# A two-layer decoder step on eight cores: attention jobs in periods of two, and three loads moved into the last half-pass

**Profile.** The page is one execution under the profiler, slowest core; times in us unless marked ns, Lnnn a source line. Parts: engine busy times, 40 slices in busy tenths (PEclk is TensorE's granted clock), DMA queues, the critical chain, the costliest instruction groups (busy, mean ns, idle before and its releaser), DMA issues.

```text
span 2682.4 us, 58262 instructions; the slowest of 8 cores (2664.8 to 2682.4 us)
## 1 busy us (share of the span) xinstructions
PE 2461.4 (92%) x20298; PEld 1315.2 (49%) x20298; DVE 1178.2 (44%) x2186; ACT 1195.5 (45%) x2237; POOL 787.2 (29%) x873
## 2 busy tenths in 40 slices
PE   5859999999999999999989967999898899999898
PEld 1535554555555555555555533444453345555443
DVE  1454644554446446455454452322226632332233
ACT  2665454454554544545545532454212235544422
POOL 2233332332233233322422424233104311222133
PEclk9879999999999999999999988999999999999899
DMA  9644245243443452453332547565402330331433
GB/s 234 131 142 73 61 79 76 61 105 43 80 92 41 92 75 64 81 78 76 89 40 72 114 86 134 153 192 185 52 1 25 43 50 1 68 64 30 102 132 129
DMA packets 357340, 231.00 MB, mean 86 GB/s; under 512 B 190598, under 2 KB 329998, under 8 KB 355003
## 3 DMA queue, kind: packets, MB, share of 16 engines
q1 hardware_dynamic: 242628, 184.56, 24.0%
q0 software_dynamic: 114432, 42.71, 17.2%
HBM read 205.70 MB, written 64.46 MB: 101 GB/s over the span
## 4 chain that ended last, share of the span: by engine, by line
PE 68%; DVE 9%; issue 7%; ACT 4%; DMA 4%; SPq 3%; POOL 3%; another core or an unknown queue 0%; DVEq 0%; PEld 0%; ACTq 0%; PEldq 0%; POOLq 0%
PE pair L502 18%; PE pair L740 7%; PE pair L516 5%; PE pair L1811 4%; PE pair L2561 4%; PE pair L2210 4%; PE pair L1941 3%; DVE pair L963 3%; PE pair L613 3%; PE pair L587 2%; PE pair L2203 2%; PE pair L2217 2%; PE pair L550 2%; SPq L1345 2%; DVE tconv L984 1%
## 5 line engine op out<-in xcount | busy, mean ns | idle before, releaser
L963 DVE SCALAR_TENSOR_TENSOR pair<-T,pair 128x512 f32<-128x512 bf16 x704 | 453.0, 690 | 374.8 <-PE pair L587 355.6
L817 ACT ACTIVATE pT<-pair 128x1024 bf16<-128x1024 f32 x352 | 360.6, 1024 | 534.3 <-DVE pair L963 523.8
L502 PE MATMUL pair<-hT,w 128*128 128x512 bf16 x2048 | 489.5, 383 | 26.8 <-ACT V L797 10.7
L502 PEld LDWEIGHTS pair<-hT,w 128*128 128x128 bf16 x2048 | 183.6, 98 | 241.6 <-issue 49.8
L516 PE MATMUL pair<-w,hT 128*128 128x256 bf16 x2048 | 248.9, 276 | 8.8 <-DVE tconv L988 3.4
L740 PE MATMUL pair<-hT,yt 128*128 128x512 bf16 x1024 | 228.1, 383 | 8.1 <-DMA yt<-Ysc 7.6
L502 PE MATMUL pair<-hT,wg 128*128 128x512 bf16 x1024 | 230.4, 382 | 0.0
L516 PEld LDWEIGHTS pair<-w,hT 128*128 128x128 bf16 x2048 | 193.6, 99 | 45.5 <-issue 15.0
L613 PE MATMUL pair<-pT,V 128*64 128x64 bf16 (+3 forms) x3328 | 144.5, 215 | 38.1 <-ACT pT L817 22.5
L740 PEld LDWEIGHTS pair<-hT,yt 128*128 128x128 bf16 x1024 | 99.1, 98 | 130.5 <-issue 15.4
L502 PEld LDWEIGHTS pair<-hT,wg 128*128 128x128 bf16 x1024 | 97.7, 98 | 123.7 <-issue 14.0
(11 more groups left out here) (296 smaller groups left out, 3705.6 us busy)
## 6 DMA issues: line engine op xcount, KB each, us to landing
V<-VN SPq DMA_DIRECT2D x32, 512.0 KB, 5.9
yt<-Ysc SPq DMA_DIRECT2D x16, 1024.0 KB, 5.7
xbuf<-xp SPq DMA_DIRECT2D x32, 512.0 KB, 5.4
V<-xp SPq DMA_DIRECT2D x24, 512.0 KB, 8.3
w<-w_in_e POOLq DMA_DIRECT2D x48, 256.0 KB, 9.0
awq<-ada_w_o SPq DMA_DIRECT2D x24, 512.0 KB, 5.2
awp<-ada_w_e SPq DMA_DIRECT2D x4, 2048.0 KB, 12.7
VN<-V SPq DMA_DIRECT2D x16, 512.0 KB, 3.4
```

The costliest lines, as they stand in the source:

```text
L502: i = e.matmul(p[:, :], lhsT=W[:, k, c0:c0 + 128], rhs=hT[:, k, t0:t0 + 512], start=k == 0, stop=k == 7)
L817: e.activation(out=l.pT[J % 3].rearrange("p h n -> p (h n)"), in_=pair[J % 2][:, :], func=AF.Exp).then_inc(*l.exp.up(J))
L963: i = e.scalar_tensor_tensor(out=v, in0=t, scalar=float(SLOPES[2 * g + hh] * DIL[kind[1]]), in1=v, op0=ALU.mult, op1=ALU.add)
```

**Starting point.**

- median of the runs: 2661.06 us
- the profiled execution: 2683.91 us, span 2682.4 us
- TensorE busy (PE): 2461.4 us, 92%
- ScalarE, VectorE, GpSimd busy: 1195.5, 1178.2, 787.2 us
- PE busy in 300 to 350, 900 to 950, 1300 to 1350 us: 49.06, 49.16, 49.42 of 50 us
- PE busy in 1550 to 1600 and 1650 to 1700 us: 34.75 and 34.87 of 50 us, clock 0.79 and 0.83
- bias (L963, VectorE): 704 x 690 ns, two for a job
- exponential (L817, ScalarE): 352 x 1024 ns, one for a job
- `final` on ScalarE (L825, L827): 0.63 and 0.63 us
- issue of the columns shT, gsc (L1686, L1687) on the sync queue: 1.73 and 4.34 us

**Reference program.**

```python
DIL_PATTERNS = ((128, 1), (512, 4), (2048, 16))
def dilated_attn_prompt(q, k, v, slopes):
    for w, d in DIL_PATTERNS:            # blocks of nk = w // d keys, with the block before
        ...
        s = jnp.einsum('bnirhd,bnjrhd->bnrhij', qs, kk)
        bias = -slopes[:, None, None] * (dist * d).astype(jnp.float32)
        s = jnp.where(valid[None, :, None, None], s + bias, -jnp.inf)
        ...                              # softmax; outputs of the patterns merged by their sums
def even_layer(x, c, g, aw, ab, w_in, cw, cb, w_out, conv_prev, buf_k, buf_v):
    shift, scale, gate = adaln(c, aw, ab)
    h = rmsnorm(x, g) * (1 + scale) + shift
    bg, cg, xv, ga, q, k, v, gb = split_cols(h @ w_in, ...)
    y_a, conv_new = short_conv(bg, cg, xv, cw, cb, conv_prev)
    y_a = y_a * jax.nn.silu(ga)
    o = dilated_attn_prompt(q, k, v, slopes)
    y_b = o.reshape(Bn, L, W_B).astype(x.dtype) * jax.nn.silu(gb)
    out = jnp.concatenate([y_a, y_b], axis=-1) @ w_out
    return x + gate * out, ...
```

**Modification.** In the half-passes jobs are now taken in periods of two: both jobs' scores, then the weighing of the two jobs of the period before, then the units of both slots. ScalarE and VectorE follow the same order: two exponentials (or biases), a normalisation that is due, the units. In the last half-pass the sync engine now loads the modulation columns of layer 1 (after slot 2) and the first x tile of the output stage (slot 6), whose buffers are moved to memory that is free by then; the output stage's first eviction waits for the columns alone, and the tables of layer 1 are waited for later.

```diff
-    def pvs_at(h, s):
-        out = []
-        for x in (s - 2, s - 1):
-            if 0 <= x < njobs(h):
-                late_one = job_of(h, x)[2] and x > 0
-                if (x == s - 2) == late_one:
-                    out.append(x)
-        return out
+    def pvs_at(h, p2):
+        n, k = njobs(h), len(tiles_of(h))
+        def at(x):
+            return x // 2 + (2 if x % 2 and x % k == 0 else 1)
+        return [x for x in range(n) if at(x) == p2]
+
+    def final_at(h, p2):
+        k = len(tiles_of(h))
+        return [r4 for r4 in range(4) if k * (r4 + 1) - 1 in pvs_at(h, p2)]
...
# l_pe (TensorE)
-            for s in range(n + 1):
-                if s < n:
-                    scores(h, s)
-                    for u in units_at(h, s):
-                        unit(h, u)
+            for p2 in range(n // 2 + 1):
+                if 2 * p2 < n:
+                    scores(h, 2 * p2)
+                    scores(h, 2 * p2 + 1)
                 elif h < NH - 1:
                     proj(h + 1, "ga", 0)
                     proj(h + 1, "ga", 1)
-                for x in pvs_at(h, s):
+                for x in pvs_at(h, p2):
                     weigh(h, x)
-                if h % 2 and s in TAIL:
-                    tail(h // 2, TAIL[s])
-                if (h, s) in PIECES:
-                    piece(PIECES.index((h, s)))
+                for s in (2 * p2, 2 * p2 + 1):
+                    if s < n:
+                        for u in units_at(h, s):
+                            unit(h, u)
+                    if h % 2 and s in TAIL:
+                        tail(h // 2, TAIL[s])
+                    if (h, s) in PIECES:
+                        piece(PIECES.index((h, s)))
...
# l_act (ScalarE); l_dve has the same with bias in place of expo
-            for s in range(n + 1):
-                if s >= k + 1 and (s - 1) % k == 0:
-                    final(4 * h + (s - 1) // k - 1)
-                if s < n:
-                    expo(h, s)
-                    for u in units_at(h, s):
-                        unit(h, u)
-                if h % 2 and s in TAIL:
-                    tail(h // 2, TAIL[s])
-            final(4 * h + 3)
+            for p2 in range(n // 2 + 1):
+                if 2 * p2 < n:
+                    expo(h, 2 * p2)
+                    expo(h, 2 * p2 + 1)
+                for r4 in final_at(h, p2):
+                    final(4 * h + r4)
+                for s in (2 * p2, 2 * p2 + 1):
+                    if s < n:
+                        for u in units_at(h, s):
+                            unit(h, u)
+                    if h % 2 and s in TAIL:
+                        tail(h // 2, TAIL[s])
...
# l_sp (sync engine)
+                if h == NH - 1 and s == 2:
+                    e.wait_ge(*mods_out.at(23))
+                    for a, t in ((0, shT), (1, gsc)):
+                        e.dma_start(out=t[:, 1, :], in_=MODS[1, a, NS].rearrange("(j p) -> p j", p=128), allow_slow_non_contiguous=True).then_inc(*later_in.up("columns", 16))
...
+                    for b in range(2):
+                        e.wait_ge(*l.kvo_out[b].at((h, 6 + b)))
+                    e.dma_start(out=o0.n.xbuf[0], in_=xrow[0, 0]).then_inc(*o0.n.x_in[0].up(0, 16))
...
# o0: buffers, first eviction, sync engine
+    kvo_off = m_off + 6144 + 4 * 4096 + 1280
+    assert A.off <= kvo_off
+    A.off = kvo_off
     o0.n.xbuf = [A.alloc("xbuf", [D], F32) for _ in range(3)]
...
             if pr == 0:
-                e.wait_ge(*later_in.at())
+                e.wait_ge(*later_in.at("columns"))
...
-        ld_x(0)
+        ld_x(1)
         ld_y(2)
-        ld_x(1)
-        e.dma_start(out=shT[:, 1, :], in_=MODS[1, 0, NS].rearrange("(j p) -> p j", p=128), allow_slow_non_contiguous=True).then_inc(*later_in.up(None, 16))
-        e.dma_start(out=gsc[:, 1, :], in_=MODS[1, 1, NS].rearrange("(j p) -> p j", p=128), allow_slow_non_contiguous=True).then_inc(*later_in.up(None, 16))
+        e.wait_ge(*later_in.at("columns"))
         for k in later:
             e.dma_start(out=later[k], in_=C[k]).then_inc(*later_in.up(None, 16))
         ld_x(2)
...
     def s_act(e):
+        e.wait_ge(*later_in.at())
```

More of the change, by code:

```diff
@@ L889, in l_act @@
             n = njobs(h)
-            k = len(tiles_of(h))
-            for s in range(n + 1):
-                if s >= k + 1 and (s - 1) % k == 0:
-                    final(4 * h + (s - 1) // k - 1)
-                if s < n:
-                    expo(h, s)
-                    for u in units_at(h, s):
-                        unit(h, u)
-                if h % 2 and s in TAIL:
-                    tail(h // 2, TAIL[s])
-            final(4 * h + 3)
+            for p2 in range(n // 2 + 1):
[10 more added lines that the diff above has]
+                        tail(h // 2, TAIL[s])
             if h % 2 == 0:
@@ L1109, in l_dve @@
             n = njobs(h)
[L1110 to L1125, removed]
+            for p2 in range(n // 2 + 1):
+                if 2 * p2 < n:
+                    bias(h, 2 * p2)
+                    bias(h, 2 * p2 + 1)
+                for r4 in final_at(h, p2):
+                    final(4 * h + r4)
+                for s in (2 * p2, 2 * p2 + 1):
+                    if s < n:
+                        for u in units_at(h, s):
+                            unit(h, u)
+                    if h % 2 and TAIL.get(s) == "o":
+                        tail(h // 2, "den")
+                    elif h % 2 and s in TAIL and TAIL[s] != "den":
+                        tail(h // 2, TAIL[s])
+                    if (h, s) in PIECES:
+                        piece(PIECES.index((h, s)))
         stage_end(e, l.kt_d.at(), l.on_d.at(), l.bg_d.at(), l.t_dve.at(), l.am.at())
@@ L1253, in l_pool @@
             n = njobs(h)
[L1254 to L1263, removed]
+            for p2 in range(n // 2 + 1):
+                for s in (2 * p2, 2 * p2 + 1):
+                    if s < n:
+                        for u in units_at(h, s):
+                            unit(h, u)
+                    if h % 2 and s == 4 and h < NH - 1:
+                        loadg(h // 2 + 1)
+                for r4 in final_at(h, p2):
+                    final(4 * h + r4)
         stage_end(e, l.one.at(), l.yb_d.at(), l.ya.at())
@@ L1428, in l_sp @@
             n = njobs(h)
-            k = len(tiles_of(h))
-            for s in range(n + 1):
+            for s in range(n + 2):
                 if s < n:
@@ L1433, in l_sp @@
                         unit(h, u)
-                if s >= k + 1 and (s - 1) % k == 0:
-                    final(4 * h + (s - 1) // k - 1)
+                if s % 2:
+                    for r4 in final_at(h, s // 2):
+                        final(4 * h + r4)
                 if h % 2 and s in TAIL:
                     tail(h // 2, TAIL[s])
+                if h == NH - 1 and s == 2:
+                    e.wait_ge(*mods_out.at(23))
+                    for a, t in ((0, shT), (1, gsc)):
+                        e.dma_start(out=t[:, 1, :], in_=MODS[1, a, NS].rearrange("(j p) -> p j", p=128), allow_slow_non_contiguous=True).then_inc(*later_in.up("columns", 16))
                 if h == NH - 1 and s == 6:
```

**After the run.** New time over old: 1.031, so slower.

The changed kernel took 2756.03 us (median, 2748.68 to 2794.77) against 2660.68 us for the kernel before in the same session: ratio 1.031, interval 1.0239 to 1.0382. It is slower by 3.1%. The ratio leaves out the changed kernel's longest execution, in which two cores ran at a lower granted clock (0.95, the others 0.97), and so it is not the quotient of the two medians. Forecast were 2615 us.

The account below looks back on a forecast made before the run. TensorE was taken to bound the half-passes, so only its own time and waits count. From 2661 us, less 53, less 8, plus 25, less 10, it predicted 2615 us, between 2575 and 2656.

Parts of the forecast that it names:

- a step that the forecast named: Projections' two PSUM banks: evictions queue on ScalarE behind two exponentials and a normalisation; adds 25 us, about 0.4 each.
- fewer changes of work: TensorE in the half-passes: 480 fewer changes of kind of work at 0.11 us each, 53 us saved.
- 8 for exponentials: Half-passes: with periods of 5 to 6 us, 8 of the 12 us that weighing waited for biases and exponentials come back.
- 10 for the loads: Output stage: columns are there before, so 10 us of TensorE's wait for the next normalised tiles come back.
- the strongest way to the other side: Projection banks: all 64 normalisations hold them some 2 us each, 128 us instead of 25, near 2718 us.
- its chance of 0.05: Whole kernel: the chance given to a result slower by over 2%.

**Why the prediction was wrong.**

**The main cause of the slowdown** is a step that the forecast named and sized at a third: the normalisation of the weighing banks, `final`, which the change puts behind two exponentials on ScalarE. With it ahead of them, and all else of the change kept, the kernel ran at 0.9996 of the time before instead of 1.031. That is 3.1 points, some 84 us, or 1.3 us for each of the 64 normalisations, where 25 us were forecast. The converse shows it too: the kernel before, with its normalisation put behind one exponential and nothing else changed, became slower by 4.3%.

This is only one half of the miss. Forecast were 46 us less than before, measured were some 84 more, which makes 130 us. The place of the normalisation is 59 of them (84 for 25). The other 70 are a gain that did not come: the forecast's remaining terms (53 us for fewer changes of work, 8 for exponentials, 10 for the loads) say 71 us faster, and with the normalisation ahead the kernel was 1 us faster, with an interval from 8 us faster to 6 slower.

The table has TensorE's time in the fourteen half-passes from the first sample tail to the last, in the profiled executions (us, means of the six cores whose traces lack no matmuls). The rest of this part goes back to it.

| kernel | span of the fourteen half-passes | TensorE busy | idle |
|---|---|---|---|
| before | 1275 | 1225 | 50 |
| changed | 1340 | 1192 | 147 |
| changed, normalisation ahead of the exponentials | 1265 | 1186 | 79 |
| the same, and a projection ahead of the weighing | 1277 | 1193 | 85 |
| before, normalisation behind the exponential | 1366 | 1241 | 125 |

**What the step had wrong.** The forecast looked for the cost at the two banks of the projections (an eviction queued behind 1.3 us of ScalarE work) and gave each normalisation 0.4 us. It did not follow the chain that ends in the release of banks 4 and 5: the scores of two jobs, four biases, the second exponential, the two steps of the reciprocal, the multiplication on VectorE. Its own numbers come close to showing it: 4.2 us for the biases and exponentials of two jobs, 0.63 and 0.63 for the reciprocal and, in the trace before, 0.69 for the multiplication make some 6.2 us. By the changed kernel's trace it is 7.3 us in one period and 6.2 to 6.7 us in most (from the period's scores to the end of `onorm`), with a period of 5.4 us in which the very next weighing needs the bank, about 6 us after those scores. TensorE waited for `onorm` 35 times in fourteen half-passes, 37.6 us in all on core 4, and behind VectorE's wait of some 2.5 us for the reciprocal the evictions of turned keys (28.1 us of waits) came late; those of U (27.3 us) were late on ScalarE. Moving VectorE's multiplication behind its evictions made those waits small, but the wait for `onorm` grew to 60.4 us and the ratio fell from 1.031 to 1.026, within the interval: it is one delay, the late normalisation, and it shows wherever it is let through.

The forecast's sentence on the strongest way to the other side came nearest (2 us for each normalisation, 2718 us), and its chance of 0.05 was too low. But it is near in part by luck: 128 us is more than the 84 measured, and the sum stays below the measured time only because it still counts the gains that did not come.

The Trainium skill, "PSUM — Partial Sum Buffer", section "Engine vs sequencer instructions", says that the queues of ScalarE and VectorE are strictly first in, first out. The trace agrees: in a period of the changed kernel at 1052 us on core 4 four transposes of keys were done by about 1055.1 us, and their copy out of PSUM ran at 1058.22, right behind `onorm`, which had waited 2.55 us for ScalarE; TensorE lost 1.66 us for that bank.

```profile
1057.61 0.69 DVE L999 TENSOR_TENSOR onorm<-pair,rec 128x512 f32<-128x512 f32 x1 [2.55 <-ACT rec L831]
1058.22 0.68 DVE L980 COPY kT<-pair 128x512 bf16<-128x512 bf16 x1
```

**Fewer changes of work on TensorE (53 us forecast): nearly right by the trace.** A stretch of the kernel before that holds two jobs is, in its chain of waits on core 4:

```profile
1206.33 0.37 PE pair L613 x16
1206.70 0.22 PE pair L635 x2
1206.92 0.40 PE pair L587 x8
...
1209.81 0.40 PE pair L587 x8
1210.21 1.85 PE pair L516 x16
1212.06 0.34 PE pair L587 x4
```

From 1206.33 to 1212.06 it has two weighings, two score tiles and two projections: 5.73 us. The same work in the changed kernel, scores to scores, is 5.35 us (1067.41 to 1072.76 us on core 0, and 5.36 on core 4). That is 0.38 us for one period, by which an estimate for all 176 periods, less what the old order had side by side already, would be about 60 us. The table gives less: with the normalisation ahead TensorE was busy 39 us less than before in fourteen of the sixteen half-passes, where the forecast's 53 us make 46. Putting 112 projections ahead of the weighing again took the ratio from 0.9996 to 1.0026, some 8 us or 0.07 us each. The Trainium skill, "TensorEngine Tiling (Array Packing)", section "Key Properties", says that a change of tiling mode drains TensorE. The trace is in line with it: scores use 64 of the array's rows and weighing 64 of its columns, projections all of it, and weighing matmuls stand 0.34 us in the chain behind a projection and 0.22 us behind other weighing.

**And yet the periods win next to nothing with the normalisation in its right place.** Their kernel at 0.9996 stands beside the kernel before with only the three loads moved, at 0.9979. On the mean of all eight cores the fourteen half-passes take 1263 us against 1274 before: 11 us of the 46 expected there. The table says where the saved work went: TensorE is busy 39 us less and idle 29 us more. In the rows of TensorE's waits the new idle time is mostly in front of projections and turns that wait for their two banks: on cores 0, 1 and 6 the waits on the eviction of values `V` came to 18.5 to 20 us (3.5 on cores 1 and 3 before), those on U to 17 (9 before), those on `kT` to 5 or 6 (0 to 0.4 before). So the wait that the forecast priced at 25 us is there, at about its size, without any normalisation behind the exponentials. What the forecast had left out is the wait for the weighing banks. Putting a projection ahead of the weighing did not win it back (0.3% slower). Outside this stretch the one from the first scores to the first sample tail became some 9 us longer (145.9 us against 137.3, mean of eight cores). Why is not settled.

**Weighing no longer waits for exponentials (8 us forecast): half right.** That wait was 8.6 us in fourteen half-passes before on core 4 and is not among the listed ones after. But the scores of the next period now wait for the exponentials, which free their banks: 4.6 us in the changed kernel and 10.5 us with the normalisation ahead, both on core 4. On cores 0, 1 and 6 of the latter TensorE's waits on exponentials came to 6.9 to 9.5 us, as much as before (6.8 to 8.6). The wait moved and was not won.

**The loads (10 us forecast): right for the stage, not separated from noise in the whole.** The output projection became 12 to 14 us shorter with the change and 11 to 13 us with the three loads moved and nothing else. That kernel took 0.9979 of the time before, about 6 us less, with an interval up to 1.0011.

**What to carry to other kernels.**

Where an engine works in order, put first what frees a buffer that the bottleneck wants next, and last what has slack: here the normalisation stood on the way to the next weighing, the exponentials could be 1.3 us later at a price of at most 6 us of waits in fourteen half-passes, and exchanging two calls was worth 3.1%. When jobs are batched, redraw the longest chain that releases each buffer with the new order, and compare it with the new distance to the next use; pricing only the instructions that were moved misses it. Saved time on a busy engine counts only as far as nothing else then sets the pace: about 39 us of saved work came to 11.

**What the runs showed that was not expected.**

A wait of a bottleneck engine is dearer than its own row says. In the kernel before with its normalisation put behind the exponential, TensorE's row on `onorm` held 51.9 us on core 4, and the kernel lost 4.3%, some 114 us. By the table 75 us of that are idle time in the fourteen half-passes: beside `onorm`, the rows on exponentials grew from about 8 us to 20 or more and those on U from 9 to 18 (cores 0, 1 and 6, against 1 and 3 before). Another 16 us are busy time, for the same work. Part of that can be seen in the granted clock. On core 4 of that kernel TensorE waited 2.18 us for an exponential and soon after 0.66 us for an eviction:

```profile
1066.07 0.41 PE L613 MATMUL pair<-pT,V 128*64 128x256 bf16 x4 [2.18 <-ACT pT L817]
...
1068.02 3.29 PE L502 MATMUL pair<-hT,w 128*128 128x512 bf16 x8 [0.66 <-ACT U L805]
```

TensorE was busy 1.67 of 2.5 us from 1062 to 1064.5, none of the next 1.5 us and 1.29 of the 2 us from 1066 to 1068, all at a granted clock of 1.00. From 1068 to 1071 us the granted clock was 0.56 on the mean, between its two levels of 1.2 and 2.4 GHz, from 1071 to 1072 it was 0.62, and from 1072 on 1.00. The projection at 1068.02 took 3.29 us for eight matmuls that took 1.90 us at the full clock (core 1 at 1052.97). How much of the 16 us this makes is not worked out.
